# Two time steps at once in the S5 recurrence of a twelve-stage kernel

**Profile.** One profiled execution on the slowest core, in us unless ns is written; L12 is line 12 of the kernel. 1 busy time (PEld: TensorE's weight loads), 2 busy tenths in 40 slices (PEclk: granted clock), 3 DMA queues, 4 the chain that ended last, 5 costly groups with the idle time before them and its releaser, 6 DMA issues.

```text
span 3236.5 us, 40485 instructions
## 1 busy us (share of the span) xinstructions
PE 2833.3 (88%) x16182; PEld 2062.0 (64%) x16182; DVE 1629.6 (50%) x2116; ACT 901.8 (28%) x1011; POOL 304.3 (9%) x358
## 2 busy tenths in 40 slices
PE   8888999998869999997889999899734599989998
PEld 8786444443865444444878879688612478788787
DVE  7755111113553111113676556765699675557754
ACT  4422110102431110102334434344200144343442
POOL 2000000000000000000020000000488200002000
PEclk9898999999979999999999999899856799999999
DMA  9204999999417999997324554355400145542450
GB/s 301 89 1 156 394 422 422 422 422 331 139 71 314 422 422 422 422 410 272 118 91 148 191 162 142 98 191 183 116 1 0 55 160 189 156 130 79 146 192 26
DMA packets 274114, 681.79 MB, mean 211 GB/s; under 512 B 10984, under 2 KB 207856, under 8 KB 223296
## 3 DMA queue, kind: packets, MB, share of 16 engines
q1 hardware_dynamic: 266080, 639.79, 53.0%
q0 software_dynamic: 7904, 40.19, 3.5%
HBM read 678.88 MB, written 1.05 MB: 210 GB/s over the span
## 4 chain that ended last, share of the span: by engine, by line
PE 57%; DVE 18%; DMA 17%; ACT 2%; issue 2%; POOL 2%; SPq 0%; DVEq 0%; ACTq 0%; POOLq 0%
DMA ring<-moe_w 16%; PE psum L536 10%; PE psum L552 7%; PE psum L1646 7%; PE psum L537 5%; PE psum L325 5%; PE psum L336 5%; PE psum L312 4%; PE psum L1671 2%; DVE ring_r L286 2%; DVE scratch L3058 2%; PE psum L2210 2%; PE psum L1629 1%; DVE scratch L808 1%; DVE h L468 1%
## 5 line engine op out<-in xcount | busy, mean ns | idle before, releaser
L536 PE MATMUL psum<-scratch_r,scratch_r 128*128 128x512 f32 x1408 | 499.1, 399 | 1.7 <-DVE scratch_r L418 1.6
L1646 PE MATMUL psum<-ring,scratch 128*64 128x512 f32 x2016 | 450.2, 595 | 44.3 <-DMA ring<-moe_w 44.3
L537 PE MATMUL psum<-scratch_r,ring_r 128*128 128x256 f32 x1408 | 395.3, 281 | 0.0
L1646 PEld LDWEIGHTS psum<-ring,scratch 128*64 128x64 f32 x2016 | 146.7, 137 | 321.9 <-issue 318.0
L536 PEld LDWEIGHTS psum<-scratch_r,scratch_r 128*128 128x128 f32 x1408 | 264.5, 188 | 70.3 <-DVE scratch_r L418 5.0
L588 DVE TENSOR_TENSOR ring_r<-ring,scratch_r 128x2048 fp32r<-128x2048 f32 x132 | 294.7, 2286 | 19.4 <-ACT scratch_r L581 19.2
L286 DVE TENSOR_TENSOR ring_r<-ring,scratch_r 128x2048 fp32r<-128x2048 f32 x88 | 203.6, 2321 | 173.1 <-ACT scratch_r L281 171.9
L1845 DVE SCALAR_TENSOR_TENSOR hT_r<-psum,small,hT_r 128x512 fp32r<-128x512 f32 x66 | 46.5, 747 | 453.5 <-ACT hT_r L1784 453.5
L537 PEld LDWEIGHTS psum<-scratch_r,ring_r 128*128 128x128 f32 x1408 | 265.9, 189 | 1.4
L581 ACT CAST scratch_r<-ring 128x2048 fp32r<-128x2048 f32 x132 | 247.1, 1912 | 60.4 <-PE psum L552 60.2
L552 PE MATMUL psum<-scratch_r 128*128 128x512 f32 x704 | 225.2, 392 | 0.0
(11 more groups left out here) (512 smaller groups left out, 4925.2 us busy)
## 6 DMA issues: line engine op xcount, KB each, us to landing
ring<-moe_w SPq DMA_DIRECT2D x372, 1024.0 KB, 20.7
ring<-ffn_w_gate_up SPq DMA_DIRECT2D x88, 1024.0 KB, 5.1
ring<-ffn_w_down SPq DMA_DIRECT2D x44, 1024.0 KB, 4.8
ring<-hgrn_w_in SPq DMA_DIRECT2D x32, 1024.0 KB, 5.5
scratch<-moe_w POOLq DMA_DIRECT2D x24, 1024.0 KB, 10.8
ring<-a_w_in SPq DMA_DIRECT2D x16, 1024.0 KB, 12.4
ring<-mlstm_w_in SPq DMA_DIRECT2D x12, 1024.0 KB, 5.3
ring<-kv_w SPq DMA_DIRECT2D x8, 1024.0 KB, 11.9
```

Of the source, the lines that this page charges most:

```text
L536: pe.matmul(bank, w[0][:, j, fc], both[:, :, j, :], start=(j == 0), stop=False)
L537: mm = pe.matmul(bank[:, 0:T], w[1][:, j, fc], both[:, 0, j, :], start=False, stop=(j == KT - 1))
L1646: mm = pe.matmul(psum[c, k, :], xg[:, j, c], ws[x][:, i, k, :], start=(j == 0), stop=(j == KT - 1))
```

**Timings so far.**

| what | value |
|---|---|
| median of three runs | 3239.03 us |
| the profiled execution itself | 3238.09 us |
| its span in the trace | 3236.5 us |
| TensorE busy | 2833.3 us (88%) |
| VectorE busy | 1629.6 us (50%) |
| GpSimd busy | 304.3 us (9%) |
| granted TensorE clock, mean | 0.938 |

**Task.**

```
u    = x @ w_in                                   # 256 x 1024
dt   = exp(log_dt);  abar = exp((a_re + i a_im) dt)
bbar = (abar - 1) / (a_re + i a_im) * b           # 64 x 64 x 16, complex
s[t] = abar * s[t-1] + bbar @ u[t]                # per group, 64 complex states
y[t] = Re(c @ s[t]) + d * u[t]
z    = gelu(y) @ w_out;   out = z[:, :1024] * sigmoid(z[:, 1024:])
```

**Patch.** The recurrence takes two time steps at once. With the odd steps' states S[k] = s[2k+1] it is S[k] = abar^2 S[k-1] + (abar bbar) u[2k] + bbar u[2k+1], and the outputs are y[2k+1] = C S[k] and y[2k] = (C abar) S[k-1] + (C bbar) u[2k].

- `s5_u` is stored with its even and odd steps apart (ScalarE's copy writes with a stride).
- VectorE's rounds work on 128 columns (`S5_K`) where they had 256, with `mag2` for `mag`, and the tables hold 128 steps of the doubled angle (powers from k + 1 on).
- `bu` is the sum of two matmuls: abar bbar by the even steps, bbar by the odd steps.
- y takes nine matmuls per quarter: four with C for the odd steps; for the even steps one with `s5_lag0` (C bbar) and four with `s5_CT_a` (C abar).
- The set-up forms three matrices more. VectorE forms abar bbar (`bTa`) beside bbar, and C abar out of the turned C; TensorE forms C bbar in round 0 (`lag0`), and ScalarE copies it.
- The two tables share one scratch buffer now, as do the two w and the two g; the copy of the base table into `hT` is gone.

The four products of the rotation back are left unsummed on VectorE and go through C on TensorE in both kernels.

```diff
         def declare_s5():
-            t = tiles_of("u", 4, "act") + tiles_of("bT", 4, "act") + tiles_of("cT", 4, "act")
+            t = tiles_of("u", 4, "act")
+            for name in ("bTa", "cT", "bT"):
+                t += tiles_of(name, 4, "act")
             for q in range(KT):
                 t += [("bu", QT * q + j, "dve") for j in range(QT)]
+                if q == 0:
+                    t += [("lag0", 0, "act")]
...
-                        mm = e.matmul(bank[rows_, 0:T], s5_CT[:, r * KT + q, rows_], x,
-                                      start=(n == 0), stop=(n == len(terms) - 1))
+                        e.matmul(bank[rows_, S5_K:T], s5_CT[:, r * KT + q, rows_], x, start=(n == 0), stop=(n == 3))
+                    e.matmul(bank[rows_, 0:S5_K], s5_lag0[rows_, q, :], u8[rows_, q, 0, :], start=True, stop=False)
+                    for n, (r, x) in enumerate(terms):
+                        mm = e.matmul(bank[rows_, 1:S5_K], s5_CT_a[:, r * KT + q, rows_], x[:, 0:S5_K - 1],
+                                      start=False, stop=(n == 3))
                 mm.then_inc(psum_ready, 1)
 
+            def lag0():
+
+                pe.wait_ge(*bank_free("s5", "lag0"))
+                bank = bank_of("s5", "lag0")
+                for q in range(KT):
+                    for j in range(QT):
+                        rows_ = slice(32 * j, 32 * j + 32)
+                        for r in range(2):
+                            mm = e.matmul(bank[rows_, 32 * q:32 * q + 32], b_tiles[:, r, QT * q + j, :],
+                                          s5_CT[:, r * KT + q, rows_], start=(r == 0), stop=(r == 1))
+                mm.then_inc(psum_ready, 1)
...
-                        mm = e.matmul(bank[:, r * T:(r + 1) * T], s5_BT[rows_, r * KT + q, :], u8[rows_, q, :],
-                                      start=True, stop=True)
+                        x = bank[:, r * S5_K:(r + 1) * S5_K]
+                        e.matmul(x, s5_BT_a[rows_, r * KT + q, :], u8[rows_, q, 0, :], start=True, stop=False)
+                        mm = e.matmul(x, s5_BT[rows_, r * KT + q, :], u8[rows_, q, 1, :], start=False, stop=True)
...
+                if q == 0:
+                    lag0()
+                if q == 1:
+                    pe.wait_ge(*taken("s5", "lag0"))
...
-                for k in range(S5_DOUBLED, 8):
-                    last = double(tab, s5_pt[min(q, 1)], k, tiles)
+                for k in range(S5_DOUBLED, 7):
+                    last = double(tab, s5_pt, k, tiles)
...
+            def b_tiles(cr, ci):
+
+                sh = [P, S5_TILES, S5_C]
...
+            b_tiles(car, cai)
...
+            dve.wait_ge(psum_ready, job("s5", "bTa", 3))
+            b_tiles(cr, ci)
+
+            dve.wait_ge(psum_ready, job("s5", "cT", 3))
+            dve.wait_ge(*taken("s5", "cT", 3))
+            sh = [P, S5_TILES, 2 * S5_C]
+            for r, op in enumerate((ALU.add, ALU.subtract)):
+                v.tensor_tensor(s5_Ca_tiles[:, r, :, :], s5_C_tiles[:, r, :, :], bc(ar, sh), ALU.mult).then_inc(dve_step, 1)
...
-                    mag = s5["mag"][:, QT * q + j:QT * q + j + 1].broadcast_to([P, T])
+                    mag = mag2[:, QT * q + j:QT * q + j + 1].broadcast_to([P, S5_K])
```

More of the change, by code:

```diff
@@ L2723, in quad, with two_quads @@
             return x.rearrange("p (r a t) -> p r a t", r=2, a=QT)
-        s5_tab = [quad(scr(4)), quad(scr(5))]
-        s5_w, s5_g = [quad(scr(6)), quad(scr(8))], [quad(scr(7)), quad(scr(9))]
+        CHUNK = 2
+        S5_K = T // CHUNK
+        def two_quads(b):
+            return [quad(scr(b, UNIT // 2, i * (UNIT // 2))) for i in range(2)]
+        s5_tab, s5_w, s5_g = two_quads(4), two_quads(6), two_quads(7)
+        s5_BT_a, s5_CT_a = m16(scr(8)), m16(scr(5))
+        s5_C_tiles, s5_Ca_tiles = (scr(n).rearrange("p (r m c) -> p r m c", r=2, c=2 * S5_C) for n in (2, 5))
+        s5_Ca_tmp = scr(7, 1024).rearrange("p (m c) -> p m c", c=2 * S5_C)
+        s5_lag0 = scr(9, 256, 512).rearrange("p (q c) -> p q c", q=KT)
         s5_oT = [x.rearrange("p (j t) -> p j t", j=KT) for x in (scr_r(0), scr_r(3))]
@@ L2732, in build @@
         s5_ldt = small[:, 704:704 + S5_G]
[L2734 to L2735 removed]
+        s5_pt = scr(9, 512).rearrange("p (r a t) -> p r a t", r=2, a=QT)
         S5_DOUBLED = 4
@@ L2756, in s5_pe @@
             c16 = scr(5).rearrange("p (m n) -> p m n", n=P)
-            for name, src in (("bT", b16), ("cT", c16)):
-                pe.wait_ge(sem("s5_bcT"), 1 if name == "bT" else 2)
+            for k, (name, src) in enumerate((("bTa", b16), ("cT", c16), ("bT", b16))):
+                pe.wait_ge(sem("s5_bcT"), k + 1)
                 for i in range(4):
@@ L2764, in s5_pe @@
                     mm.then_inc(psum_ready, 1)
-            u8 = heads(s5_u)
+            u8 = s5_u.rearrange("p (q i k) -> p q i k", q=KT, i=CHUNK)
             for i in range(4):
                 pe.wait_ge(*taken("s5", "u", i))
-            pe.wait_ge(*taken("s5", "cT", 3))
+            pe.wait_ge(*taken("s5", "bT", 3))
             def y_of(q):
@@ L2814, in s5_act @@
                 bank = bank_of("s5", "u", i)
-                a.copy(s5_u[:, 512 * i:512 * (i + 1)], bank).then_inc(act_took, 1)
+                a.copy(s5_u[:, 512 * i:512 * (i + 1)].rearrange("p (q i k) -> p q k i", q=2, i=CHUNK),
+                       bank.rearrange("p (q k i) -> p q k i", q=2, i=CHUNK)).then_inc(act_took, 1)
                 act.wait_ge(act_took, act_reads.next())
@@ L2818, in s5_act @@
                     unit_high(act, plan["s5_in"] + 2 + i)
-            for name, dst in (("bT", s5_BT), ("cT", s5_CT)):
+            for name, dst in (("bTa", s5_BT_a), ("cT", s5_CT), ("bT", s5_BT)):
                 for i in range(4):
@@ L2824, in s5_act @@
                     act.wait_ge(act_took, act_reads.next())
+            act.wait_ge(psum_ready, job("s5", "lag0"))
+            a.copy(s5_lag0, bank_of("s5", "lag0")[:, 0:32 * KT].rearrange("p (q c) -> p q c", q=KT)).then_inc(act_took, 1)
+            act.wait_ge(act_took, act_reads.next())
             for q in range(KT):
@@ L2860, in double @@
                 n = 1 << k
-                pc, ps = (bc(s5_pow[:, r, k, tiles], [P, tiles.stop - tiles.start, n]) for r in range(2))
+                pc, ps = (bc(s5_pow[:, r, k + 1, tiles], [P, tiles.stop - tiles.start, n]) for r in range(2))
                 c0, s0 = tab[:, 0, :, 0:n], tab[:, 1, :, 0:n]
@@ L2875, in double @@
                 return g.tensor_tensor(s1, s1, x1, ALU.add)
-            g.memset(s5_base[0][:, 0, :, 0:1], 1.0).then_inc(pool_step, 1)
+            g.memset(s5_base[:, 0, :, 0:1], 1.0).then_inc(pool_step, 1)
             pool.wait_ge(pool_step, pool_steps.next())
-            g.memset(s5_base[0][:, 1, :, 0:1], 0.0).then_inc(pool_step, 1)
+            g.memset(s5_base[:, 1, :, 0:1], 0.0).then_inc(pool_step, 1)
             pool.wait_ge(pool_step, pool_steps.next())
             for k in range(S5_DOUBLED):
-                double(s5_base[0], s5_base_pt, k, slice(0, S5_TILES)).then_inc(pool_step, 1)
+                double(s5_base, s5_base_pt, k, slice(0, S5_TILES)).then_inc(pool_step, 1)
                 pool.wait_ge(pool_step, pool_steps.next())
             for q in range(KT):
[L2885 to L2888, removed]
                 if q >= 2:
@@ L2968, in s5_dve @@
             nr, ni, den, cr, ci = (s5[k] for k in ("nr", "r", "den", "cr", "ci"))
-            v.tensor_tensor(nr, s5["mag"], c1, ALU.mult).then_inc(dve_step, 1)
+            ar, ai, mag2, car, cai = th_, ni, s5["half"], s5["sin"], s5["n"]
+            v.tensor_tensor(mag2, s5["mag"], s5["mag"], ALU.mult).then_inc(dve_step, 1)
             dve.wait_ge(dve_step, dve_steps.next())
-            v.tensor_scalar(nr, nr, -1.0, None, ALU.add).then_inc(dve_step, 1)
+            v.tensor_tensor(ar, s5["mag"], c1, ALU.mult).then_inc(dve_step, 1)
+            dve.wait_ge(dve_step, dve_steps.next())
+            v.tensor_scalar(nr, ar, -1.0, None, ALU.add).then_inc(dve_step, 1)
             dve.wait_ge(dve_step, dve_steps.next())
@@ L2991, in s5_dve @@
                 dve.wait_ge(dve_step, dve_steps.next())
+            for dst, x, y, op in ((car, cr, ci, ALU.subtract), (cai, ci, cr, ALU.add)):
+                v.tensor_tensor(dst, x, ar, ALU.mult).then_inc(dve_step, 1)
+                dve.wait_ge(dve_step, dve_steps.next())
+                v.tensor_tensor(tmp, y, ai, ALU.mult).then_inc(dve_step, 1)
+                dve.wait_ge(dve_step, dve_steps.next())
+                v.tensor_tensor(dst, dst, tmp, op).then_inc(dve_step, 1)
+                dve.wait_ge(dve_step, dve_steps.next())
             v.memset(scr(3), 0.0).then_inc(dve_step, 1)
@@ L2994, in s5_dve @@
             dve.wait_ge(sem("s5_landed"), 16 * 4)
-            for b in range(2):
-                ps = slice(64 * b, 64 * b + 64)
-                sh = [64, S5_TILES, S5_C]
+            def b_tiles(cr, ci):
+                sh = [P, S5_TILES, S5_C]
```

(29 more changed lines are left out.)

10 lines of the change are left out of this document (5 added, 5 removed).

**Outcome.** The edit saved 2.7% of the run time.

The changed kernel takes 3149.97 us (median of four runs, 3146.78 to 3153.01) against 3239.53 of the kernel before in the same comparison; the ratio on record is 0.9731, 95% interval 0.9715 to 0.9747 (the quotient of the two medians, 0.9724, lies inside it). Forecast were 3153, in a range of 3144 to 3172.

A forecast was written before the change was run, and what follows sets the result against it. The S5 stage was taken to be bound by VectorE, one instruction after the other. Terms of -88.6, +0.7, +1.9 and +0.5 gave -85.5 us, from 3238.1 to 3152.6; median 3153.5, forecast 3153, range 3144 to 3172.

The forecast's parts named there:

- eight rounds: S5 recurrence, bound by VectorE: its eight rounds fall from 200.6 us to 112, saving 88.6.
- set-up: Before round 0, more VectorE work but a shorter first table: round 0 begins 0.7 us later (-3 to +6).
- last y: TensorE's y of round 7, standing alone: 8.5 us against 6.6, +1.9 (bounds 3.9 and 14.4 us).
- C by B in round 0: TensorE's 64 new matmuls of 32 columns: mostly hidden, or delaying round 1 by up to 15 us; taken +0.5.
- stage: The whole S5 mixer stage: -88.6 + 0.7 + 1.9 + 0.5 = -85.5 us.
- The round alone: VectorE's round without GpSimd waits: 12.4 us, where the last round was 19.9; a 128-column scan taken at 0.42.
- The turns: VectorE's waits for GpSimd in a round: 1.9 us, between 0 and the 5.9 of the kernel before.
- The table in time: GpSimd builds a round's table in 12 to 13 us, within about one round of 14.3 us.
- PSUM: The skill's 65 ns per VectorE access to PSUM would add 4 us over eight rounds (3157); the trace doesn't show it.
- The rival built on it: TensorE becomes the bound as tiling changes drain it in y: rounds of 17.5 us, 3178 us; chance 0.11.

The follow-up runs named there:

- the repeat: The changed kernel run once more, unaltered, on the same chip as a second run of y's other matmul order: 3148.42 us, ratio 0.9726.
- the first experiment: The changed kernel with GpSimd's doublings of tables 2 to 7 left out: 3139.26 us, ratio 0.9698.
- the second: The kernel before with the same doublings of tables 2 to 7 left out: 3201.80 us, ratio 0.9894.
- the order by terms: The changed kernel with y's four C-by-B matmuls first, then term by term over the four quarters: 3145.37 us, ratio 0.9722; run again, 3144.93.

**Why the prediction was right.**

Step by step, forecast and measured in the profiled pair:

| step | forecast, us | measured, us |
|---|---|---|
| eight rounds | 200.6 to 112, -88.6 | 111.9 (2346.54 to 2458.42), -88.7 |
| set-up | +0.7 (-3 to +6) | +1.7 |
| last y | +1.9 | +1.1 (+2.6 in the repeat) |
| C by B in round 0 | +0.5 | 0 |
| stage | -85.5 | -85.9 |

*The round alone*: 12.4 and 12.43; a 128-column scan costs 0.42 and its gap, the value taken, not the 0.72 or 0.36 of its bounds. *The turns*: 1.9 per round forecast, 2.0 measured in rounds 3 to 6 (14.47 less 12.43), 1.75 of it in the scans (5.38 less 3.63), beside which six GpSimd instructions of 256 columns stand, priced at 1.5; the first experiment takes them away, 10.6 us, and the second shows them in the kernel before. *The table in time*: forecast 12 to 13 us of GpSimd's time per round, "that fits, by little"; it took 10.9 (14.47 less the idle 3.58), since its products beside the scans were not slowed. *PSUM*: eight products of 0.42 each, no dearer than 256 columns from SBUF; the four microseconds that were estimated from the Trainium skill (Perfetto Trace Analysis, Optimizing Scalar/DVE Operations) did not come.

Some terms were off in size or reading. Those listed for the round alone add up to 12.3, not 12.4; the measured gap between two products is nearer 0.04 than 0.03 (0.46 a product less its 0.42), which makes up the rest. The sentence that a wait is about as long as the GpSimd instruction in progress is not what its rows say: a scan lost 0.21 beside products that take 0.88 there and 0.61 alone. The sum went by the 0.21, so it held. The product of C and B was priced at 0.06 to 0.2 us a record; it took 2.01 us for 128, at a granted clock of 0.50:

```profile
2347.47 2.01 PE L2805 MATMUL psum<-scratch 128*32 128x32 f32 x128 [1.46 <-DVE scratch L3109]
```

The last y was worked out as 60 steps with 4.3 us at the lower clock. The overlap of four records per joint was there, the changes of tiling added 0.12 each, but the clock was not at its lower level first in either profiled execution of this kernel. In one it was at 1.00 throughout; in the other it began at 1.00, fell to 0.50 some 1.8 us in and came back some 3 us later:

```profile
2458.20:2459.90 1.70, 1.62 (x13) 1.23 (x14) 0.93 (x3) 0.82 (x2) 0.00 (x0) 1.00 0.00 0
...
2460.20:2463.10 2.90, 2.90 (x18) 1.87 (x17) 0.00 (x0) 0.00 (x0) 0.00 (x0) 0.50 0.00 0
...
2463.50:2467.50 4.00, 4.00 (x41) 2.98 (x38) 0.00 (x0) 0.00 (x0) 0.00 (x0) 1.00 0.00 0
```

That gave 7.82 and 9.35, on either side of the 8.5. The Trainium skill (TensorEngine Tiling (Array Packing), Key Properties) has a change of the tiling mode drain TensorE. A change cost some 0.12 us here; whether that is a drain, no run shows. The rival built on it asked for rounds of 17.5 us; they took 14.47. TensorE was not far away, however: in the first experiment, at 12.4 a round, VectorE waited for it.

The forecast median was 3153.5 against 3149.97 measured. The stage agrees to 0.4 us, and that closeness is partly luck: the set-up came 1.0 us over its forecast, the last y 0.8 and the product of C and B 0.5 under theirs, and with the last y of the repeat the stage would be 1.1 us over. What carries the prediction is the term of the rounds. In the profiled pair the rest of the difference stands before the stage, in unchanged code.

**What to carry to other kernels.**

Where two engines take turns, shorter instructions shorten the waits too: here the turns became some 25 of the 86 us shorter. Price a stage from a round in which the other engine is silent, and add the turns from one in which it is not. Issue independent small matmuls so that neighbours lie on different column tiles: the same 72 records took 4.33 us instead of 7.82, at half the clock.

**What the runs showed that was not expected.**

- 128 records of 32 columns on 32-column tiles took 2.01 us, 16 ns a record. Every four records the column tile changes; that this is the reason, no run shows.
- With a lighter y on TensorE (40 records for 72) the granted clock was 0.50 in the whole recurrence, and the last y was 7.4 us and not 4.6; the work saved there was given back by the clock. The count alone doesn't explain it: TensorE was busy for 13.34 of 15.70 us there, and the order by terms, with 72 records, ran at 0.50 to 0.65.
- The last y of one and the same kernel took 7.82 and 9.35 us, as the clock stayed up in one and fell for some 3 us in the other.
